# A hybrid decoder layer: six input tiles transposed by DMA instead of TensorE, a reordered start, and other PSUM banks at the end

### Which function is being tuned?

```python
h = rms_norm(x, norm_pre)
u, v, g_sg, x_lru, g_lru = split(h @ w_in, 5)
z = rms_norm(v per head group); s = chunk_spatial_mix(z, sg_w, sg_b)
y_sg = u * s * silu(g_sg)
xc = causal_conv(x_lru); hseq = rg_lru(xc); y_lru = hseq * silu(g_lru)
g_a, g_b = split(sigmoid(h @ w_merge + b_merge), 2)
merged = g_a * (y_sg @ w_branch_sg) + g_b * (y_lru @ w_branch_lru)
x = x + rms_norm(merged @ w_out, norm_post)
x = x + sigmoid(x @ w_ple_gate + b_ple_gate) * (p @ w_ple)
```

### What was edited?

Tiles 0 to 10 are transposed by TensorE as before. Tiles 11 to 16 (`TD` = 11 and above) are transposed by a DMA from `xn` straight into `hT`, issued by SyncE; no bank, no copy. `xn` has four buffers instead of three, and from step 9 on the norms run one tile further ahead. The load of the gate weights `wab` and ring loads 8 to 11 (the second stage's first weights) are issued four or five steps later. At the start, v of tile 2 is projected ahead of the transposition of tile 3, and v of tile 3 ahead of that of tile 4, and the order on ScalarE follows. In the last stage, tiles 14 and 16 take banks 2 and 3 for the gate and 4 (and 5) for the p projection, tile 15 takes banks 6 and 7 for the gate; the tanh of tile 15 is made in two halves; half of the last stores go through ScalarE's queue.

```diff
+TD = 11
     for j in range(NSTEP):
-        if j < NT:
+        if j < TD:
             take(("T", j), [6 + j % 2])
...
-        def xn(t): return halves(ylru, 16384 + (t % 3) * 2048, 1024)
+        def xn(t): return halves(ylru, 16384 + (t % 4) * 2048, 1024) if t % 4 < 3 else halves(mg, 31232, 1024)
...
-        def bank_g(t): return 2 if t == 15 else 6
-        def bank_p(t): return 4 if t == NT - 1 else 0
+        def bank_g(t): return 2 if t == 14 or t == NT - 1 else 6
+        def bank_p(t): return 4 if t == 14 or t == NT - 1 else 0
...
         def wait_hT(te, t):
+            if t >= TD:
+                te.wait_ge(d_hT[t % 4], 16 * ((t - TD) // 4 + 1))
+                return
             te.wait_ge(dve_hT if t % 2 else act_hT, t // 2 + 1)
...
             transposes(2)
-            for j in range(3, NSTEP):
-                if j < NT:
+            for j in (3, 4):
+                v_half(0, j - 1)
+                transposes(j)
+            for j in range(5, NSTEP):
+                if j < TD:
                     transposes(j)
...
-                elif t <= NB:
+                elif t < 14:
                     te.wait_ge(dve_gb, t)
+                elif t == 14:
+                    te.wait_ge(dve_x1s, 16)
                 elif t == 15:
-                    te.wait_ge(dve_x1s, 16)
+                    te.wait_ge(dve_gb, 14)
                 else:
-                    te.wait_ge(act_tgt, 16)
+                    te.wait_ge(act_tgt, 15)
...
                 if t == NT - 1:
-                    te.wait_ge(dve_x1s, NT + 1)
+                    te.wait_ge(dve_gp, 2 * 14 + 1)
...
+                    elif t == 14:
+                        te.wait_ge(dve_x1s, NT + 1)
+                    elif t == 15:
+                        te.wait_ge(dve_gp, 2 * 13 + 1 + hf)
...
             square_x(2)
-            for j in range(1, NSTEP):
-                if j + 2 < NT:
+            square_x(3)
+            copy_hT(2)
+            square_x(4)
+            square_v(0, 0)
...
+            square_v(0, 1)
+            for j in range(3, NSTEP):
+                if j < TD and j % 2 == 0 and j >= TD - 3:
+                    copy_hT(j)
+                if j < TD - 2:
                     square_x(j + 2)
-                if j < NT and j % 2 == 0:
+                if j == TD - 3:
+                    square_x(TD)
+                if TD - 2 <= j < NT - 3:
+                    square_x(j + 3)
+                if j < TD - 3 and j % 2 == 0:
                     copy_hT(j)
...
+                if t == 15:
+                    for hf in range(2):
+                        act(out=tgt(t)[:, hf * 512:(hf + 1) * 512], in_=g2[:, hf * 512:(hf + 1) * 512], func=AF.Tanh,
+                            scale=0.5)._wait_ge(pe_G, 16 + hf).then_inc(act_tgt, 1)
+                    return
...
-                if j == 10:
+                if j == 15:
                     ge.dma_start(out=wab[:].rearrange("p a b c -> p (a b c)"), in_=wab_in).then_inc(d_wab, 16)
-                if 11 <= j < 15:
-                    refill(j - 3)
+                if 15 <= j < 19:
+                    refill(j - 7)
...
+            for t in range(TD, NT):
+                sp.wait_ge(dve_xn, t + 1)
+                sp.dma_start(out=hT[:, :, t * 128:t * 128 + rows(t)], in_=xn(t)[0:rows(t), :], transpose=True).then_inc(d_hT[t % 4], 16)
```

More of the change, by code:

```diff
@@ L190, in build_nc @@
         d_o = sem("d_o")
+        d_hT = [sem(f"d_hT{i}") for i in range(4)]
         d_wab = sem("d_wab")
@@ L654, in gate @@
                         for hf in range(2):
-                            mm(psA[64 * hf:64 * hf + 64, 6 + q, 0:256], lhsT=ones_b[:, 0:64], rhs=bghi[:, hf * 512 + q * 256:hf * 512 + q * 256 + 256],
+                            mm(psA[64 * hf:64 * hf + 64, bank_g(t) + q, 0:256], lhsT=ones_b[:, 0:64], rhs=bghi[:, hf * 512 + q * 256:hf * 512 + q * 256 + 256],
                                start=True, stop=False, skip_group_check=True)
@@ L659, in gate @@
                                 s0 = 4 * hf + 2 * q
-                                i = mm(psA[64 * hf:64 * hf + 64, 6 + q, 0:256].rearrange("p (s t) -> p s t", t=128), lhsT=x1T(t)[:, k, 0:64],
+                                i = mm(psA[64 * hf:64 * hf + 64, bank_g(t) + q, 0:256].rearrange("p (s t) -> p s t", t=128), lhsT=x1T(t)[:, k, 0:64],
                                        rhs=wg[:, s0:s0 + 2, k, :], start=False, stop=(k == KC - 1), skip_group_check=True)
@@ L672, in gate @@
                                start=(k == 0 and t < NB), stop=(k == KC - 1), skip_group_check=True)
-                i.then_inc(pe_G, 1)
+                    if hf or t == 15:
+                        i.then_inc(pe_G, 1)
             def ple(t):
@@ L753, in scalar_engine @@
             square_x(2)
-            for j in range(1, NSTEP):
-                if j + 2 < NT:
-                    square_x(j + 2)
-                if j < NT and j % 2 == 0:
+            square_x(3)
+            copy_hT(2)
+            square_x(4)
+            square_v(0, 0)
+            act(out=bsb[:].rearrange("p h t -> p (h t)"), in_=psA[:, 5, :], func=AF.Copy)._wait_ge(pe_nrm, 3).then_inc(act_nrm, 1)
+            square_v(0, 1)
[3 more added lines that the diff above has]
+                if j < TD - 2:
+                    square_x(j + 2)
+                if j == TD - 3:
[3 more added lines that the diff above has]
+                if j < TD - 3 and j % 2 == 0:
                     copy_hT(j)
-                if j == 2:
-                    act(out=bsb[:].rearrange("p h t -> p (h t)"), in_=psA[:, 5, :], func=AF.Copy)._wait_ge(pe_nrm, 3).then_inc(act_nrm, 1)
                 for half, t in v_step(j):
@@ L917, in scalar_engine @@
             for q in range(2):
-                act(out=tgt(16)[:, q * 256:(q + 1) * 256], in_=psA[:, 6 + q, 0:256], func=AF.Tanh, scale=0.5)._wait_ge(pe_G, NT + q).then_inc(act_tgt, 1)
+                act(out=tgt(16)[:, q * 256:(q + 1) * 256], in_=psA[:, bank_g(16) + q, 0:256], func=AF.Tanh, scale=0.5)._wait_ge(pe_G, NT + 1 + q).then_inc(act_tgt, 1)
+            for q in range(2):
+                se.wait_ge(dve_y, 2 * NT - 1 + q)
+                se.dma_start(out=yout[TPR:NTOK, 512 + q * 256:512 + (q + 1) * 256],
+                             in_=yv(NT - 1)[64:128, q * 256:(q + 1) * 256]).then_inc(d_y[(NT - 1) % 3], 16)
         def vector_engine():
@@ L941, in norm_x @@
                     ve.wait_ge(act_nrm, 1)
-                if t >= 3:
-                    ve.wait_ge(pe_T, t - 2)
+                if t >= TD + 4:
+                    ve.wait_ge(d_hT[t % 4], 16 * ((t - 4 - TD) // 4 + 1))
+                elif t >= 4:
+                    ve.wait_ge(pe_T, t - 3)
                 stt(out=xn(t)[0:n, :], in0=xt(t)[0:n, :], scalar=smalls[0:n, sx(t) + 2:sx(t) + 3], in1=npre[0:n, :], op0=ALU.mult,
@@ L1015, in vector_engine @@
             for j in range(NSTEP + 2):
-                if 1 < j < NT and j % 2:
+                if 1 < j < TD and j % 2:
                     copy_hT(j)
@@ L1019, in vector_engine @@
                     of_step(j - 1, 1, ms_v)
-                if j + 1 < NT:
+                if j < TD - 1:
                     norm_x(j + 1)
@@ L1023, in vector_engine @@
                     copy_hT(1)
-                if j + 2 < NT:
+                if j < TD - 2:
                     ms_x(j + 2)
+                if j == TD - 2:
+                    ms_x(TD)
+                if TD - 2 <= j < NT - 2:
+                    norm_x(j + 2)
+                if TD - 2 <= j < NT - 3:
+                    ms_x(j + 3)
                 if j - 1 <= LAG:
@@ L1215, in out_gate @@
                 p = psA[:, bank_p(t), cs] if last else psA[:, bank_p(t) + part, :]
-                if part == 0 or last:
-                    ve.wait_ge(act_tgt, t + part + 1)
+                if t >= 15:
+                    ve.wait_ge(act_tgt, 16 + 2 * (t - 15) + part)
+                elif part == 0:
+                    ve.wait_ge(act_tgt, t + 1)
                 stt(out=tgt(t)[:, cs], in0=tgt(t)[:, cs], scalar=1.0, in1=p, op0=ALU.add,
@@ L1310, in gpsimd_engine @@
                     rstd_v(j - 1, 1)
-                if j + 2 < NT:
-                    t = j + 2
+                for t in [j + 2] * (j < TD - 2) + [TD] * (j == TD - 2) + [j + 3] * (TD - 2 <= j < NT - 3):
                     rstd(pool_rsx, t + 1, dve_msx, sx(t) + 1, sx(t) + 2, 1, rows(t))
@@ L1416, in sync_engine @@
                 sp.wait_ge(dve_y, 2 * NT - 1 + q)
[L1417 to L1420, removed]
+                sp.dma_start(out=yout[TPR:NTOK, q * 256:(q + 1) * 256],
+                             in_=yv(NT - 1)[0:64, q * 256:(q + 1) * 256]).then_inc(d_y[(NT - 1) % 3], 16)
             for s in range(3):
```

### What does the profiler show before the change?

One profiled execution on the slowest core, in us unless ns is written; L12 is line 12 of the kernel. 1 busy time (PEld: TensorE's weight loads), 2 busy tenths in 40 slices (PEclk: granted clock), 3 DMA queues, 4 the chain that ended last, 5 costly groups with the idle time before them and its releaser, 6 DMA issues.

```text
span 705.9 us, 10245 instructions; the slowest of 8 cores (703.8 to 705.9 us)
## 1 busy us (share of the span) xinstructions
PE 690.2 (98%) x3846; PEld 327.8 (46%) x3846; DVE 468.3 (66%) x614; ACT 340.0 (48%) x520; POOL 96.1 (14%) x164
## 2 busy tenths in 40 slices
PE   7899999999999999999999999999999999999996
PEld 3354444444554444445444444444444444444443
DVE  2789783889898988989982321413314167888886
ACT  3786436686868586686863112021020134343432
POOL 2469421010100101010111001000010000000000
PEclk9999999999999999999999999999999999999999
DMA  8975083040303123040347411321123495665563
GB/s 168 252 233 90 2 126 54 15 60 1 61 1 60 19 41 59 3 61 1 59 67 152 69 31 31 49 42 31 31 39 52 99 184 135 171 182 170 149 171 121
DMA packets 38842, 58.98 MB, mean 84 GB/s; under 512 B 20165, under 2 KB 20805, under 8 KB 38410
## 3 DMA queue, kind: packets, MB, share of 16 engines
q0 software_dynamic: 12240, 25.20, 23.2%
q1 hardware_dynamic: 26400, 33.05, 16.3%
q10 hardware_dynamic: 154, 0.07, 0.1%
HBM read 69.47 MB, written 9.72 MB: 112 GB/s over the span
## 4 chain that ended last, share of the span: by engine, by line
PE 92%; DMA 2%; DVE 2%; ACT 1%; issue 1%; POOL 1%; POOLq 0%; DVEq 0%; ACTq 0%; SPq 0%
PE psA L454 63%; PE psA L629 8%; PE psA L441 7%; PE psA L671 7%; PE psA L462 2%; PE psA L483 2%; DMA ring<-wst 2%; PE psA L693 2%; PE psA L473 1%; DMA ylru<-xin 1%; PE psA L427 1%; DVE ylru L1218 1%; DVE ylru L1222 0%; DVE ylru L944 0%; DVE ylru L1207 0%
## 5 line engine op out<-in xcount | busy, mean ns | idle before, releaser
L454 PE MATMUL psA<-hT,ring 128*128 128x512 bf16 x1536 | 338.1, 379 | 0.0
L454 PEld LDWEIGHTS psA<-hT,ring 128*128 128x128 bf16 x1536 | 148.6, 98 | 174.5 <-issue 0.4
L1265 POOL DMA_DIRECT2D ring<-wst x80 | 43.3, 551 | 394.6 <-PE psA L494 213.8
L1136 DVE SCALAR_TENSOR_TENSOR S<-S,psA 128x1024 f32<-128x1024 f32 x16 | 19.4, 1220 | 110.1 <-PE psA L454 110.1
L1051 DVE SCALAR_TENSOR_TENSOR mg<-mg,pv 128x1024 f32<-128x1024 f32 x48 | 61.6, 1284 | 20.4 <-ACT mg L771 19.5
L848 ACT ACTIVATE S<-psA,hb 128x1024 f32<-128x1024 f32 x16 | 17.8, 1115 | 118.3 <-PE psA L454 116.9
L1269 POOL TENSOR_TENSOR smalls<-smalls,nhalf 128x1 f32<-128x1 f32 (+1 forms) x67 | 47.2, 712 | 162.9 <-DVE smalls L1182 123.3
L441 PE MATMUL psA<-ring,hT 128*128 128x512 bf16 (+1 forms) x272 | 61.0, 385 | 0.9 <-DMA ring<-wst 0.4
L671 PE MATMUL psA<-hT,zy 128*128 128x512 bf16 x256 | 58.2, 379 | 0.0
L629 PE MATMUL psA<-ring,mg 128*128 128x512 bf16 x256 | 57.7, 379 | 0.1
L454 PE MATMUL psA<-zy,ring 128*128 128x512 bf16 x256 | 56.6, 379 | 0.0
(11 more groups left out here) (152 smaller groups left out, 818.1 us busy)
## 6 DMA issues: line engine op xcount, KB each, us to landing
ring<-wst POOLq DMA_DIRECT2D x80, 256.0 KB, 6.2
hT<-xin SPq DMA_DIRECT2D x16, 512.0 KB, 5.1
yout<-ylru SPq DMA_DIRECT2D x16, 512.0 KB, 3.5
ylru<-xin SPq DMA_DIRECT2D x10, 512.0 KB, 7.5
mg<-xin SPq DMA_DIRECT2D x6, 512.0 KB, 7.2
hT<-wpg POOLq DMA_DIRECT2D x2, 1024.0 KB, 17.1
S<-pin POOLq DMA_DIRECT2D x1, 1056.0 KB, 10.9
wab<-wabx POOLq DMA_DIRECT2D x1, 512.0 KB, 6.4
```

Source lines behind the costliest of these rows:

```text
L454: m = mm(psA[:, BANKS[key][h], :], lhsT=ring[:, i % NRING, k, :], rhs=src[:, k, c0:c0 + 512], start=(k == 0), stop=(k == KC - 1))
L1136: stt(out=ta(v), in0=ta(v), scalar=1.0, in1=pair(("bA", v)), op0=ALU.add, op1=ALU.mult)._wait_ge(pe_bA, v + 1).then_inc(dve_t1, 1)
L1265: ge.dma_start(out=ring[:, i % NRING].rearrange("p k n -> p (k n)"), in_=wst[i]).then_inc(d_o if i >= O0 else d_r[i % NRING], 16)
```

### What were the times without the change?

| | |
|---|---|
| time, median of 3 runs | 707.55 us (707.49 to 708.14) |
| the profiled execution's own time | 706.99 us |
| its span on the slowest core | 705.9 us (cores 703.8 to 705.9) |
| TensorE matmul busy | 690.2 us, 98% |
| VectorE busy | 468.3 us, 66% |
| ScalarE busy | 340.0 us, 48% |
| GpSimd busy | 96.1 us, 14% |
| TensorE's share of the chain that ended last | 92% |

### What was predicted before the run?

The prediction took TensorE to bound the first and last stage wherever it doesn't wait, its waits ending mostly on VectorE. It summed 707.55 - 3.0 - 1.2 - 2.2 to about 701.2 us, likely 698.5 to 704.0.

### Did it help?

The kernel now needs 0.75% less time.

The changed kernel takes 701.75 us (median of 6 runs, 701.51 to 704.15) against 707.52 us before, 5.8 us less by the medians; the ratio over the executions is 0.9925, 95% interval 0.9915 to 0.9935. A repetition gave 702.18 us, 0.9922 (0.9909 to 0.9934).

The account below looks back on a forecast made before the run.

Parts of the forecast that it names:

- The last stage: Other banks for tiles 14 to 16 remove TensorE's 0.99 and 0.52 us waits, nearly close VectorE's 2.41 us: 2.2 us gained.
- The late part of the first stage: Six tiles fewer for TensorE to transpose remove about 2.5 us, and some 0.5 us of waits with them: 3.0 us.
- The start: First stage: v of tile 2 fills TensorE's 2.59 us idle gap before transposing tile 3; 1.2 us gained.
- the first of these waits: First stage, start: v now waits directly for the copy of its own tile; no separate size given.
- The way to slower: First stage: transposing DMAs queue behind x loads, six tiles each 1.5 us late, costing 9 us, near 710 us; slower 0.06.

### Why was the prediction right, and which of its terms were not?

The prediction was 701.2 us, in a range of 698.5 to 704.0; 701.75 us was measured. The sum is nearly right partly by luck: the end gave 1.1 us more than was counted and the start 1.2 us less. The main cause of the gain is the last stage, 3.3 us, and the six tiles that TensorE no longer transposes, about 2 us.

**The last stage: predicted 2.2 us, measured 3.3 us.** The mechanism was right; this term was too small. With tile 14's gate and p projection in banks of their own, TensorE no longer waits 0.99 us for the bias addition of tile 13 and 0.52 us for a p bank, and VectorE no longer waits 2.41 us for the tanh of tile 15. From the second stage's first projection to the end it took 615.0 us in the median over the cores instead of 618.3, and with the old end alone put back 618.3 us again. By the traces the size was off in two places. VectorE's last instruction came 2.5 us sooner after the start of tile 13's gate, and the two queues for the last four stores, which the prediction mentioned but gave no price of their own, took the way from there to the end from 3.2 to 2.4 us. The Trainium skill says in DMA: Bandwidth & Descriptors, section Issuing engines are not separate DMA queues, that issuing from several engines saves only the time on the issuing sequencer. The trace agrees: the issue of the last stores fell from 2.4 us in one queue to 1.3 and 1.4 us side by side.

**The late part of the first stage: predicted 3.0 us, measured 2.6 us between the two traces.** This is the stretch from the transposition of tile 9 to the second stage's first projection; the prediction counted 2.5 us for six transpositions and 0.5 us of waits. Each transposition on TensorE did hold back the next projection by 0.44 us, and with all tiles put back on TensorE alone this stretch grew from 43.2 to 45.2 us and the median core lost 2 us. The other 0.6 us, between the kernel before (45.8 us) and that one (45.2 us), is the waits: the kernel before waits on every core 0.33 us for normalised tile 14 and loses 0.6 us there and in the next step, that one doesn't. So these waits didn't go with the six transpositions, as the prediction had it, but with the fourth buffer of normalised tiles or the later loads, which had both stayed; which of the two was not taken apart. The 2.5 us came to 2.0 because a new wait appeared, 0.7 to 1.0 us on half the cores, for VectorE to empty a PSUM bank of v; on the four cores without it the stretch takes 42.7 to 42.9 us, 2.5 us less at the best than with all tiles on TensorE. The prediction had said that VectorE nearly fills the shorter step, but had not taken the time for it out of the sum.

**The start: predicted 1.2 us, measured nothing.** This is the step that failed: "With v of tile 2 in that gap, 1.9 us of work and about 1.4 us of slow clock could go". The gap was filled, and v of tile 2 ran slowly (2.8 us and more, where others take 1.89) on one core instead of five (on one to five in other kernels with the new order, on six with the old order put back). But the new order put waits in their place: 1.21 us for ScalarE's copy of tile 2, 0.88 us for VectorE's copy of tile 3, 0.97 us for the normalised tile 5. With them the way from the transposition of tile 2 to that of tile 8 takes 15.9 us at the least; in the old order it takes 13.9 to 14.8 us on a core whose v of tile 2 is fast and 15.8 to 17.3 us on one whose v of tile 2 is slow. So the median is 15.9 us before and after, and with the old order alone put back the kernel took 702.0 us, no slower. The prediction had named the first of these waits and counted 1.2 us of the 3.3 for it and for the x tiles; the waits took all of them. The prediction read a wait and a slow matmul on one core and took them as time to be had. The eight cores of the same trace show 13.9 to 16.9 us for the stretch, and the core it took them from, with 16.9 us, was the slowest of them there.

**The way to slower.** The strongest way to a slower kernel was that the transpositions queue behind x loads and all six come 1.5 us late, 9 us in all. It did not happen, but the wait is real, behind other loads. With the gate weights and the second stage's first weights loaded beside them again, four of the six transpositions landed after 3.5 to 6.1 us, by core, instead of 3.0, and TensorE waited 0.25 to 1.6 us for one on seven of eight cores. With the later issue of those loads no core waited for one in the change's own trace; the prediction gave that part of the change no term at all. Its price was too high: one tile came late, not six.

What stays open: the slowest core lags the median core by 1.3 to 1.6 us on average in two timings of the change. On one chip it lagged by 2.6 to 2.8 us in three kernels with the new start (all tiles on TensorE, the old end, the loads at their old steps), by 1.6 us in the one with the old start (four runs, 0.6 to 2.7) and by 1.3 us in the kernel before. That points to the new start as a cost to the slowest core there, but doesn't show it: the change itself is not known to have been timed on that chip.

### What carries over to other kernels?

Work moved from the bounding engine to the DMA engines gains only what is left after the next engine's step is nearly as long, and only while the transfers around it are kept away: move those too. At the end of a kernel, price every wait and the issue of the last stores; there they all count on every core. At the start, compare the stretch on all cores before a gap on one of them is counted as a gain, and ask what the new order will wait for.

### What did the runs show of the hardware that was not expected?

- A transposing DMA of a 128x1024 tile in bfloat16 lands 3.0 to 3.1 us after its issue (medians of four by core; 3.5 to 4.5 us for the two from the fourth buffer). With weight loads beside them it is 3.5 to 6.1 us (4.5 to 5.3).
- Eight transpositions on TensorE hold the next matmul back by 0.44 us, 55 ns each, though the rows give one 231 ns: they overlap. The Trainium skill names about 275 ns for one in a kernel (TensorE: Matmul & The Clock Gate, Part 4: PE-mode transpose). That is the length of one, as the 231 ns are; what each costs in a row of eight is the 55 ns measured here.
- After waits of 1.73 and 1.21 us close together at the start, TensorE ran at a granted clock of 0.50, the 1.2 GHz level, on one core of the kernel with the old end put back; so it did on two cores with all tiles on TensorE, after waits of 1.37 and 1.59 us, each with one of 1.21. In the changed kernel one core ran on at 1.00 after waits of 0.75 and 1.21 us. The windows of the first core (stretch, length, busy time and count of PE, PEld, DVE, ACT and POOL, granted clock, DMA share, GB/s):

```profile
24.00:28.00 4.00, 4.00 (x15) 1.77 (x14) 0.35 (x3) 4.00 (x16) 1.78 (x3) 0.50 1.05 278
28.00:32.00 4.00, 3.12 (x10) 1.07 (x9) 3.65 (x7) 1.54 (x6) 1.23 (x2) 0.50 1.05 172
```

Its projections of tiles 2 and 3 took 3.57 us there instead of 1.89. With 15 more matmuls in such gaps, no core of the changed kernel slowed down at that point in the one execution profiled.
